# Regrouping the gate/up columns of the second tile and packing the sample block's down projection into the array's columns

## The diff under test

In the second tile the gate/up chunks become 512, 288 and 288 columns (blocks 0-3; blocks 4, 5 and the first quarter of 6; the rest of 6, 7 and 8), and the first four slices take them in the order 0, 1, 2. A block whose columns lie in two chunks depends on both. The down projection of block 8 alternates the two halves for each f; half 0 is written to PSUM partitions 0-63 and half 1 to partitions 64-127 of the same 512 columns, and ScalarE then copies half 1 to partitions 0-63 of the second 512 columns, where the normalisation expects it.

```diff
@@ class Gate
-            self.chunks = [(0, 512, range(0, 4)), (512, 512, range(4, 8))] + ([(1024, 64, [8])] if self.tile == 1 else [])
+            if self.tile == 1:
+                self.chunks = [(0, 512, range(0, 4)), (512, 288, range(4, 7)), (800, 288, range(6, 9))]
+            else:
+                self.chunks = [(0, 512, range(0, 4)), (512, 512, range(4, 8))]
@@ def ffn
-        if tile == 1:
+        for c in range(1, len(chunks)):
             for f in range(lead):
-                G_.unit(f, 2, held[f])
-        for f in range(lead):
-            G_.unit(f, 1, held[f])
-            events(f)
+                G_.unit(f, c, held[f])
+                if c == len(chunks) - 1:
+                    events(f)
...
         for n, b in enumerate(order(tile)):
             P = psize(b)
-            c = 2 if b == 8 else b // 4
             t0 = b * 128
+            cs = [c for c, (off, w, _) in enumerate(chunks) if off < t0 + P and t0 < off + w]
             db = dbs.next()
             d, dr = db
-            for hf in range(2):
+            if b == 8:
                 for f in range(22):
-                    mm(d[0:P, hf * 512:(hf + 1) * 512], BIG[:, f * TM + t0:f * TM + t0 + P],
-                       WD[:, f * 1024 + hf * 512:f * 1024 + (hf + 1) * 512], f == 0, f == 21, [AR[f][c], WR[f // 2]], [dr[hf]])
+                    for hf in range(2):
+                        mm(d[hf * 64:hf * 64 + 64, 0:512], BIG[:, f * TM + t0:f * TM + t0 + P],
+                           WD[:, f * 1024 + hf * 512:f * 1024 + (hf + 1) * 512], f == 0, f == 21, [AR[f][c] for c in cs] + [WR[f // 2]], [dr[0]])
                 poll()
+                acp(d[0:64, 512:1024], d[64:128, 0:512], [dr[0]], [dr[1]])
+            else:
+                for hf in range(2):
+                    for f in range(22):
+                        mm(d[0:P, hf * 512:(hf + 1) * 512], BIG[:, f * TM + t0:f * TM + t0 + P],
+                           WD[:, f * 1024 + hf * 512:f * 1024 + (hf + 1) * 512], f == 0, f == 21, [AR[f][c] for c in cs] + [WR[f // 2]], [dr[hf]])
+                    poll()
             post(b, db, True)
             after(s, b, 12.0, "act")
```

## What the kernel has to compute

```python
D_MODEL, D_FF, DEPTH = 1024, 2816, 4

def swiglu(x, w_gu, w_down):
    gate, up = jnp.split(x @ w_gu, 2, axis=-1)
    return (jax.nn.silu(gate) * up) @ w_down

def half_ffn(x, g_pre, g_post, w_gu, w_down):
    return x + 0.5 * rms_norm(swiglu(rms_norm(x, g_pre), w_gu, w_down), g_post)

for l in range(DEPTH):
    xp = half_ffn(xp, ...)      # FFN 1, prompt rows
    xs = half_ffn(xs, ...)      # FFN 1, sample rows, same weights
    ...                         # mixer
    xp = half_ffn(xp, ...)      # FFN 2
    xs = half_ffn(xs, ...)
```

## Where the time went without the edit

| | before |
|---|---|
| median of 3 runs (lowest, highest) | 5511.1 us (5504.87, 5514.72) |
| profiled execution: its time, its span | 5502.08 us, 5500.2 us |
| spans of the 8 cores | 5481.4 to 5500.2 us |
| PE busy | 5058.1 us (92%), 29656 matmuls |
| PEld (weight loads) busy | 2433.8 us (44%) |
| DVE busy | 2013.1 us (37%) |
| ACT busy | 1814.6 us (33%) |
| POOL busy | 624.8 us (11%) |
| mean granted TensorE clock | 0.97 |
| chain that ended last, PE's share | 83% |

### Profiler output for the unedited kernel

The page is one execution under the profiler, slowest core; times in us unless marked ns, Lnnn a source line. Parts: engine busy times, 40 slices in busy tenths (PEclk is TensorE's granted clock), DMA queues, the critical chain, the costliest instruction groups (busy, mean ns, idle before and its releaser), DMA issues.

```text
span 5500.2 us, 81538 instructions; the slowest of 8 cores (5481.4 to 5500.2 us)
## 1 busy us (share of the span) xinstructions
PE 5058.1 (92%) x29656; PEld 2433.8 (44%) x29656; DVE 2013.1 (37%) x2903; ACT 1814.6 (33%) x4233; POOL 624.8 (11%) x826
## 2 busy tenths in 40 slices
PE   7988999799988999899997899978999879999799
PEld 3444444344444444444443444434444434444344
DVE  2263224613255222722235422245232462324722
ACT  2243223513244223523233422235232351313521
POOL 1011010210111010110101101012100021010210
PEclk9999999999999999999998999989999899999999
DMA  8325271173523552264623445242534226262161
GB/s 149 55 48 96 47 128 36 34 124 56 92 48 58 85 94 50 44 104 106 114 38 57 74 70 90 46 76 42 101 58 78 47 45 116 43 105 45 32 106 42
DMA packets 133591, 396.00 MB, mean 72 GB/s; under 512 B 14416, under 2 KB 18128, under 8 KB 133072
## 3 DMA queue, kind: packets, MB, share of 16 engines
q0 software_dynamic: 115872, 333.58, 36.9%
q1 hardware_dynamic: 17328, 57.19, 3.5%
HBM read 714.43 MB, written 17.97 MB: 133 GB/s over the span
## 4 chain that ended last, share of the span: by engine, by line
PE 83%; DVE 8%; issue 3%; ACT 3%; DMA 2%; POOL 1%; DVEq 0%; SPq 0%; ACTq 0%; POOLq 0%
PE p L440 80%; PE p L445 3%; DVE sb_t L454 1%; DVE sb_tmp L454 1%; ACT sb_junk L448 1%; DVE sb_WD L461 1%; DMA o_kn<-sb_WD 1%; DMA sb_X<-xin 1%; DVE sb_BIG L451 1%; ACT sb_WD L448 1%; DVE sb_t L1010 1%; POOL sb_X L499 1%; ACT sb_t L448 1%; DVE sb_WD L824 0%; DVE sb_WD L451 0%
## 5 line engine op out<-in xcount | busy, mean ns | idle before, releaser
L440 PE MATMUL p<-sb_H,sb_t 128*128 128x512 bf16 (+1 forms) x15840 | 2912.7, 346 | 67.1 <-DVE sb_BIG L451 33.2
L440 PEld LDWEIGHTS p<-sb_H,sb_t 128*128 128x128 bf16 x15840 | 1346.6, 99 | 1594.4 <-issue 152.6
L440 PE MATMUL p<-sb_WD,sb_BIG 128*128 128x512 bf16 (+2 forms) x6052 | 1314.4, 377 | 5.9 <-DVE sb_BIG L461 5.9
L451 DVE TENSOR_TENSOR sb_BIG<-p,sb_t 128x512 bf16<-128x512 f32 (+3 forms) x920 | 535.9, 596 | 2016.6 <-PE p L440 1988.1
L448 ACT ACTIVATE sb_t<-p 128x512 f32<-128x512 f32 (+1 forms) x920 | 479.0, 523 | 2087.5 <-PE p L440 2085.2
L440 PEld LDWEIGHTS p<-sb_WD,sb_BIG 128*128 128x128 bf16 (+1 forms) x6052 | 586.3, 99 | 688.4 <-issue 12.0
L454 DVE SCALAR_TENSOR_TENSOR sb_tmp<-p,sb_t,sb_gP 128x1024 f32<-128x1024 f32 (+1 forms) x204 | 261.3, 1281 | 759.9 <-ACT sb_t L448 759.9
L448 ACT ACTIVATE sb_junk<-p 128x1024 bf16<-128x1024 f32 (+1 forms) x204 | 208.8, 1024 | 684.7 <-PE p L440 684.7
L454 DVE SCALAR_TENSOR_TENSOR sb_t<-sb_X,sb_t,sb_gN 128x1024 bf16<-128x1024 f32 (+1 forms) x204 | 315.0, 1544 | 322.4 <-ACT sb_t L448 322.4
L107 POOL DMA_DIRECT2D sb_t<-w_gu x352 | 191.7, 545 | 1757.3 <-PE p L440 1725.3
L440 PE MATMUL p<-sb_BIG,sb_WD 128*128 128x512 bf16 (+1 forms) x1536 | 223.4, 294 | 168.2 <-DVE sb_BIG L461 77.2
(11 more groups left out here) (92 smaller groups left out, 2233.3 us busy)
## 6 DMA issues: line engine op xcount, KB each, us to landing
sb_t<-w_gu POOLq DMA_DIRECT2D x352, 512.0 KB, 6.3
sb_WD<-w_dn POOLq DMA_DIRECT2D x176, 512.0 KB, 8.2
sb_t<-w_in POOLq DMA_DIRECT2D x64, 512.0 KB, 6.1
sb_gN<-gn SPq DMA_DIRECT2D x24, 512.0 KB, 7.9
sb_gP<-gn SPq DMA_DIRECT2D x24, 512.0 KB, 6.1
sb_X<-xin SPq DMA_DIRECT2D x16, 512.0 KB, 8.6
sb_BIG<-w_out POOLq DMA_DIRECT2D x16, 512.0 KB, 13.3
sb_t<-w_out POOLq DMA_DIRECT2D x16, 512.0 KB, 7.6
```

What stands on the lines that cost most here:

```text
L440: k.I("pe", lambda e: e.matmul(out, lhsT=lhsT, rhs=rhs, start=start, stop=stop), reads=reads, writes=writes)
L451: k.I("dve", lambda e: e.tensor_tensor(out=out, in0=in0, in1=in1, op=op), reads=reads, writes=writes)
```

## A guess before measuring

The prediction took TensorE to bound the second tile's gate/up and down projection. With 0 us from gate/up and 4.2 us a pass, 34 in eight, saved in the down projection, it forecast 5477 us, range 5466 to 5500.

## Timing with the edit

New time over old: 0.9931, so faster.

The changed kernel takes 5470.41 us (median; the fastest execution 5468.32) against 5508.88 us before in the same comparison: ratio 0.9931, 95% interval 0.9917 to 0.9945. That is 0.69% or 38 us less, 30 to 46 by the interval. Some executions of every kernel here were disturbed, with a die at a lower granted clock and a longer time; the ratios are taken from the others.

What follows compares the result with a forecast made beforehand.

Steps and rivals of the forecast that it cites:

- TensorE sets the pace in both stages: Second tile's gate/up loop and down projection: TensorE's matmuls follow each other without idle time, so TensorE bounds both.
- The new chunks: Second tile's gate/up: 512+64 becomes 288+288 with columns and matmul count unchanged; 0 us expected, at most 5 either way.
- Matmuls in different column groups run at once: Sample block's down projection: paired halves come near a factor of two, saving 4.2 us a pass, 34 in eight.
- its rivals: Follow-up alternatives for block 8's down projection: alternation itself saves, or a half-array matmul is faster by itself; no chance given.
- A pair costs 0.24 us, and switching 0.1 us a pass: Sample block's down projection: 22 pairs at 0.24 us are 5.3 us, with 0.1 for switching 5.4, against 9.62 before.
- The added copy is off the path: PSUM copy after the sample block, about 0.6 us: delays only its normalisation, while TensorE has eight more blocks to do.
- The way to slower: Down projection: no overlap and 352 matmuls each paying a 0.1 us switch, 35 us more, 5546 us; slower given 0.04.

## Afterwards

### Why the prediction was right, and where its terms were off

The time fell because the two halves of the sample block's down projection run in the array at the same time, one in the array's columns 0-63 and one in 64-127 (two column groups). In each of the second tile's eight FFN passes their 44 matmuls took 9.62 us before and 4.87 us after, on every one of the 8 cores; 4.75 us less, eight times, is 38.0 us, and the measured gain is 38 us (5508.88 to 5470.41 us, ratio 0.9931, interval 0.9917 to 0.9945). The prediction was 5477 us, with 34 us to be won by just this.

- *TensorE sets the pace in both stages, so what it saves comes off the end.* Right: in the last FFN pass before, TensorE was busy in 138.00 of 138.00 us of gate/up (5262 to 5400) and in 79.00 of 79.00 of the down projection (5406 to 5485), and the busy time that TensorE lost in that one group (77.5 to 39.5 us) is the time that the kernel lost.
- *The new chunks (the groups of streamed columns in gate/up, 512, 288 and 288 in place of 512, 512 and 64) are worth 0 us, at most 5 either way.* Right as far as it was measured: with the chunks alone the ratio was 1.0001 (0.9988 to 1.0014, up to 8 us either way), and one of the 22 slices of the hidden width took 7.38 us with either split. The reason is that a matmul's share of the array here is its columns plus hardly anything: 16 matmuls of 288 columns took 1.96 us, 0.1225 each, so the pair takes 0.245 us; 512 and 64 columns took 0.216 and about 0.03. Same columns, same number of matmuls, same time. The 64-column matmul had looked like waste, since its weight load is recorded at 99 ns, three times its share; but the loads overlap each other and the matmuls. What the split did change is the weight loads' busy time, 2433.8 to 2624.9 us with the chunks alone and the same number of loads, 99 ns each as before: spread out, they cover each other less. That costs nothing, as the ratio shows.
- *Matmuls in different column groups run at once, as the sample block's scores in the mixer show.* Right, and the step that carried the forecast. Two runs separate it from its rivals: with the halves alternating but both in the same columns, the 44 matmuls took 9.61 us and the kernel 0.9994 of the time before (0.9965 to 1.0024); with the halves in different columns but one after the other, 8.78 us. The whole gain needs both, different columns and an order in which the halves' matmuls lie close together. With the packed down projection alone, chunks as before, the ratio was 0.9936 (0.9918 to 0.9953), the gain of the whole.
- *A pair costs 0.24 us, and switching 0.1 us a pass.* Too dear: 22 pairs took 4.87 us, 0.221 each with both ends in it, hardly more than the 0.216 of one matmul. The 0.24 left a margin; the row that the overlap was read from, the scores' short matmuls of 128 and 64 columns, went through only about twice as fast in four column groups (0.65 us of columns in 0.30). With 512 columns next to none of the margin was needed. No new cost of switching was seen either: beside 0.216 us for each matmul in turn a pass has 0.12 us left before (9.62 - 44 x 0.216), and beside 0.216 us for each pair the same 0.12 after (4.87 - 22 x 0.216), and the pause in the weight loads ahead of block 0 is 0.41 us in both. These two terms, 0.55 us a pass, are the 4 us by which the saving was put too low; the other 2 us between 5477 and 5470.41 are the base, 5511.1 us in the forecast and 5508.88 in the comparison.
- *The added copy is off the path.* Right: it took 0.57 us on ScalarE after block 8, while TensorE went on with block 0 at once.
- *The way to slower was that halves do not overlap and each of the 352 matmuls pays a switch of 0.1 us between the column groups.* It did not happen: the halves overlap, and a pair, with both groups in it, costs what one matmul cost.

The Trainium skill, in "TensorEngine Tiling (Array Packing)", section Theoretical Speedup, gives up to twofold for a stationary operand of at most 64 columns; this trace agrees, 9.62 / 4.87 = 1.98. The Trainium skill, on the same page, section Instruction Overhead, lets a matmul of 1 column cost as much as one of 60; at 64 columns, just above that, the trace shows about 0.03 us and so no waste that a wider group could win back.

### What to carry to other kernels

Where TensorE sets the pace and a matmul's stationary operand has 64 columns, look for a second such matmul with other moving data, put the two outputs in different halves of the PSUM partitions, and issue them alternately: here 44 matmuls went from 9.62 to 4.87 us. If later work wants both outputs on the same partitions, a copy is added (0.57 us a pass here, on an engine with time to spare). Placement without alternation gave 0.84 of those 4.75 us. Before regrouping columns, subtract eviction times in a steady stretch to get what a matmul really costs; where a short one costs its columns alone, regrouping moves nothing.

### What was not expected of the hardware

With the halves one after the other in different columns, TensorE started matmuls of the second half beside the last four of the first: from 5405.03 us on seven weight loads came in the time of three, and the 44 matmuls took 8.78 us instead of 9.62. In each of 64 passes (8 on each of 8 cores) 18 matmuls started one at a time, then four pairs, then 18 one at a time. The names in the trace do not tell the halves apart, so that one of each pair is of the second half is read from the count (18 and 4 are the 22 of the first half) and from the pace (one column group gives one matmul in 0.216 us, and with both halves in the same columns no two started together), not seen by name. What bounds the reach at four was not tried. The Trainium skill, in "TensorE: Matmul & The Clock Gate", section The mechanism, says that matmuls start and end strictly in program order; in that order the seam could save one matmul, 0.216 us, and this run saved 0.84 a pass, so for matmuls of different column groups the measurement speaks against it.
